# A decoder step with SSD and S5 branches: own places for the tanh of the z tiles, and group 0's gate in the other groups' steps

### Which function is being tuned?

```python
proj = rms_norm(x, g) @ lp['w_in']                # -> z | x,B,C | dt | u | gate_a | gate_b
xbc = silu(causal_conv(xbc, conv0, conv_w, conv_b))
y, ssm_new = ssd_chunked(xs, dt, a, bm, cm, ssm0) # 8 groups of 8 heads
y = y + xs * d_ssm
y = y.reshape(bsz, L, D_INNER) * silu(z)          # the gate
y_a = rms_norm(y, norm_ssm) @ w_ssm_out
y_b = s5_branch(u, ...)                           # S5, GELU, GLU projection
merged = sigmoid(g_a) * y_a + sigmoid(g_b) * y_b
x = x + rms_norm(merged @ w_out); x = x + rms_norm(swiglu(rms_norm(x)))
```

### What was edited?

The tanh of the z tiles gets four places of its own, at the start of `xdt`, in place of two in `craw`. So `z_tanh` no longer waits for the convolution's last output or for the product two tiles back, and `conv_in` no longer waits for the products; `z_tanh` waits instead until the third intra-chunk product of the group before (`y2_ready`) has read `xdt`. And in group 0 step 23 (the gate) is done together with step 22 at t = 23, so that the steps 24 to 26 come at t = 24 to 26, as in the other groups; the store that had been put behind group 0 (step 26) now comes at t = 26.

```diff
--- before.py
+++ after.py
@@ -155,8 +155,8 @@
     return g * 7 + ((C_IT1 - 28) // RING + t // RING)
 
 
-STEPS0 = {8: (2, 3), 9: (4, 5), 10: (6,), 11: (7, 8), 12: (9, 10), 13: (11, 12), **{t: (t - 1,) for t in range(14, 25)},
-          25: (24,), 26: (25,), 27: (27,)}
+STEPS0 = {8: (2, 3), 9: (4, 5), 10: (6,), 11: (7, 8), 12: (9, 10), 13: (11, 12), **{t: (t - 1,) for t in range(14, 23)},
+          23: (22, 23), 24: (24,), 25: (25,), 26: (26,), 27: (27,)}
 
 
 H0_PRODUCTS = {12: 0, 14: 2, 16: 4, 18: 6}
@@ -252,7 +252,7 @@
     h0, at = sb("h0", [P, DB, 512], F32, at)
     bdx, _ = sb("bdx", [32, DB, HEADS], F32, used["yb"][0])
     cth = craw[:, :, 3:3 + XO]
-    th = craw[:, :, 3:3 + T]
+    th = xdt[:, :, :].rearrange("p c n -> p (c n)")[:, 0:4 * T].rearrange("p (k t) -> p k t", k=4)
 
 
     at = ssd_at
@@ -519,7 +519,6 @@
                     group_chunk(t, 0)
                 for x in STEPS0[t]:
                     side_dmas(x, 0, True, True)
-            side_dmas(26, 0, True, True)
 
             def iteration(g):
                 for t in range(28):
@@ -800,8 +799,6 @@
                 act.wait_ge(multiplied, c_last + 1)
                 wait(act, "conv_tapped", n * 18 + 3 * (k - 1))
                 wait(act, "conv_out", n * 6 + (k - 1))
-                if k < 2:
-                    wait(act, "z_done", n * 4)
                 b = k % 2
                 src = acc_of(par, 8 + k // 2)[k % 2]
                 copy(craw[:, b, 3:3 + SEQ], src[:, 0:SEQ])
@@ -820,10 +817,8 @@
 
             def z_tanh(k, n, c_last, par):
                 act.wait_ge(multiplied, c_last + 1)
-                wait(act, "z_done", n * 4 + (k - 1))
-                if k < 2:
-                    act.wait_ge(sem("conv_out"), n * 6 + 6)
-                nc.scalar.activation(th[:, k % 2, :], acc_of(par, 11 + k // 2)[k % 2][:, 0:T], ACT.Tanh, scale=0.5).then_inc(sem("z_tanh"), 1)
+                wait(act, "y2_ready", n)
+                nc.scalar.activation(th[:, k, :], acc_of(par, 11 + k // 2)[k % 2][:, 0:T], ACT.Tanh, scale=0.5).then_inc(sem("z_tanh"), 1)
 
             def seg_exp(c, g):
                 act.wait_ge(sem("seg_clamped"), g * 3 + (c + 1))
@@ -1312,7 +1307,7 @@
 
             def z_silu(k, n, parn, par):
                 dve.wait_ge(sem("z_tanh"), n * 4 + (k + 1))
-                stt(zs[:, parn, k, :], th[:, k % 2, :], 1.0, acc_of(par, 11 + k // 2)[k % 2][:, 0:T],
+                stt(zs[:, parn, k, :], th[:, k, :], 1.0, acc_of(par, 11 + k // 2)[k % 2][:, 0:T],
                     ALU.add, ALU.mult).then_inc(sem("z_done"), 1)
 
             def ya_add(og, m, c_last, pair):
```

### What does the profiler show before the change?

One profiled execution on the slowest core, in us unless ns is written; L12 is line 12 of the kernel. 1 busy time (PEld: TensorE's weight loads), 2 busy tenths in 40 slices (PEclk: granted clock), 3 DMA queues, 4 the chain that ended last, 5 costly groups with the idle time before them and its releaser, 6 DMA issues.

```text
span 2407.1 us, 50052 instructions
## 1 busy us (share of the span) xinstructions
PE 2385.0 (99%) x19326; PEld 2333.5 (97%) x19326; DVE 1662.3 (69%) x3010; ACT 1076.8 (45%) x1599; POOL 42.4 (2%) x86
## 2 busy tenths in 40 slices
PE   9999999999999999999999999999999999999998
PEld 9999999999999999999999999999999999999998
DVE  7887988979888877798966655555555555544444
ACT  6553544535454444545553334543334333333332
POOL 1000000000000000000400000000000000000000
PEclk9999999999999999999999999999999999999999
DMA  7666756667576677555876766465555555565443
GB/s 211 198 206 191 230 182 208 205 197 235 179 214 195 206 245 205 151 163 152 223 214 192 199 204 197 147 181 161 163 171 162 161 169 166 165 198 167 159 159 122
DMA packets 563495, 448.34 MB, mean 186 GB/s; under 512 B 38224, under 2 KB 542640, under 8 KB 562224
## 3 DMA queue, kind: packets, MB, share of 16 engines
q1 hardware_dynamic: 553600, 431.38, 59.6%
q10 hardware_dynamic: 5904, 10.15, 1.3%
q0 software_dynamic: 3840, 4.75, 0.9%
HBM read 409.39 MB, written 36.76 MB: 185 GB/s over the span
## 4 chain that ended last, share of the span: by engine, by line
PE 94%; DVE 4%; issue 1%; ACT 1%; POOL 0%; DVEq 0%; ACTq 0%; POOLq 0%
PE acc L1992 29%; PE acc L1993 29%; PE acc L1994 29%; PE side L1979 2%; PE side L2078 1%; DVE w_lo L1250 1%; PE side L2149 1%; PE side L2130 1%; PE side L2002 0%; PE side L2266 0%; PE side L2289 0%; DVE qc L1668 0%; DVE tm L1662 0%; DVE tm L1663 0%; ACT w_hi L766 0%
## 5 line engine op out<-in xcount | busy, mean ns | idle before, releaser
L1250 DVE TENSOR_TENSOR w_lo<-raw,w_hi 128x1024 fp32r<-128x1024 f32 (+2 forms) x692 | 830.0, 1207 | 517.5 <-ACT w_hi L766 513.1
L766 ACT ACTIVATE w_hi<-raw 128x1024 fp32r<-128x1024 f32 (+2 forms) x692 | 716.2, 1044 | 907.8 <-PE acc L1994 901.2
L1992 PE MATMUL acc<-h_hi,w_hi 128*128 128x288 f32 x3472 | 1033.0, 298 | 2.7 <-DVE w_lo L1250 2.6
L1994 PE MATMUL acc<-h_hi,w_lo 128*128 128x288 f32 x3472 | 1025.6, 295 | 0.0
L1993 PE MATMUL acc<-h_lo,w_hi 128*128 128x288 f32 x3472 | 1025.4, 295 | 0.0
L1992 PEld LDWEIGHTS acc<-h_hi,w_hi 128*128 128x128 f32 x3472 | 652.6, 188 | 10.4 <-issue 3.4
L1993 PEld LDWEIGHTS acc<-h_lo,w_hi 128*128 128x128 f32 x3472 | 653.2, 188 | 1.4
L1994 PEld LDWEIGHTS acc<-h_hi,w_lo 128*128 128x128 f32 x3472 | 652.8, 188 | 0.0
L1994 PE MATMUL acc<-f_hi,w_lo 128*128 128x288 f32 x704 | 208.0, 295 | 0.0
L1993 PE MATMUL acc<-f_lo,w_hi 128*128 128x288 f32 x704 | 207.9, 295 | 0.0
L1992 PE MATMUL acc<-f_hi,w_hi 128*128 128x288 f32 x704 | 207.8, 295 | 0.0
(11 more groups left out here) (357 smaller groups left out, 2515.2 us busy)
## 6 DMA issues: line engine op xcount, KB each, us to landing
raw<-in_w_in_dram SPq DMA_DIRECT2D x512, 256.0 KB, 3.5
raw<-in_w_ffn_up_dram SPq DMA_DIRECT2D x352, 256.0 KB, 3.4
raw<-in_w_ffn_down_dram SPq DMA_DIRECT2D x160, 256.0 KB, 2.9
raw<-in_w_ssm_out_dram SPq DMA_DIRECT2D x128, 256.0 KB, 3.4
raw<-in_w_glu_dram SPq DMA_DIRECT2D x128, 256.0 KB, 3.7
h<-in_state_ssm_dram SPq DMA_DIRECT2D x32, 512.0 KB, 6.5
out_ssm_sample_dram<-h SPq DMA_DIRECT2D x32, 512.0 KB, 3.0
raw<-in_w_out_dram SPq DMA_DIRECT2D x64, 256.0 KB, 3.1
```

The lines of the kernel that those rows point to most:

```text
L766: copy = lambda out, in_, **k: nc.scalar.activation(out, in_, ACT.Copy, **k)
L1250: tt(w_lo[:, slot, 0:n], raw[:, slot, 0:n], w_hi[:, slot, 0:n].bitcast(F32), ALU.subtract).then_inc(lo_ready, 1)
L1992: mm(o_, wh, xh[:, kt, :], start=first and i == 0, stop=False)
L1994: done = mm(o_, wl, xh[:, kt, :], start=False, stop=last and i == n - 1)
```

### How fast was the old version?

| | |
|---|---|
| median of 3 runs | 2412.33 us (2412.18 to 2412.59) |
| profiled execution | 2408.88 us, span 2407.1 us |
| TensorE matmul (PE) busy | 2385.0 us, 99% of the span |
| VectorE (DVE) busy | 1662.3 us, 69% |
| ScalarE (ACT) busy | 1076.8 us, 45% |
| HBM traffic | 185 GB/s over the span |
| chain that ended last | PE 94%, DVE 4%, issue 1%, ACT 1% |

### Faster or slower?

Change in run time: -0.18%.

| | before | after |
|---|---|---|
| median, on the same chip | 2412.07 us (18 runs) | 2407.12 us (18 runs) |
| ratio, 95% interval | | 0.9982 [0.9976, 0.9989] |
| span of the profiled execution | 2407.1 us | 2404.8 us |
| TensorE busy in it | 2385.0 us | 2384.0 us |

The change makes the kernel 0.18% faster (0.11% to 0.24%), which is 4.3 us by the ratio. The forecast was 2408.4 us.

What follows compares the result with a forecast made beforehand. TensorE was taken to bound the kernel, busy 2385.0 of 2407.1 us. An SiLU 2.3 us sooner plus 1.7 us of slow clock made 4.0 us, for a forecast of 2408.4 us (0.16% faster), range 2406.6 to 2411.0.

Steps and rivals of the forecast that it cites:

- Where the time would be gained: Seam between groups 0 and 1: TensorE's longest single wait in the first 1000 us, 3.6 us, is what the change touches.
- How the wait would shrink: Seam: VectorE's 1.72 us of low parts fill 2.30 us idle; SiLU about 2.3 us sooner, about 1.3 us wait remains.
- That the freed tanh was part of it: Before the seam, 165 to 170 us: ScalarE came late because z tanh awaited the last convolution output; the change removes that.
- That the places bring nothing in the other groups: Other groups: TensorE never waits for z there, so the new tanh places bring nothing.
- The clock: Behind the seam's wait: slow clock over two 5 us stretches lost 1.7 us; a 1.3 us wait should not lower it.
- the forecast's sum of 2.3 and 1.7: Seam: SiLU about 2.3 us sooner plus 1.7 us of slow clock regained, 4.0 us in all.
- The way in which it could have been slower: Seam: gate ahead of first clamp delays later work by 1.3 us, wait grows to about 5 us, 2414 us; slower 0.06.

Runs made afterwards that it cites:

- the wait put back: Whole change, but VectorE makes group 1's second z tile's SiLU after the next pass's first weight split; 2411.37 us against 2410.5 before, ratio 1.0003 [0.9994, 1.0012].

### Why was the prediction right, and where one of its steps was not needed?

The change made the kernel 0.18% faster (ratio 0.9982, interval 0.9976 to 0.9989), and the cause lies in one place, the seam between the passes of group 0 and group 1: there TensorE waits 1.5 us for the SiLU of the second z tile instead of 3.6 us, and its clock no longer falls behind the wait. With the whole change in place but that SiLU put a little later, so that TensorE waited 4.1 us, the kernel was back at the time of the kernel before (ratio 1.0003 [0.9994, 1.0012]).

- **Where the time would be gained: right.** The prediction had TensorE as the limit and picked out the one wait of it that the change touches, 3.6 us of a span of 2407.1 us. TensorE's other waits in the first 1000 us kept their lengths: 2.0, 1.5, 1.0 and 0.6 us before and after.
- **How the wait would shrink: right in size.** It said that VectorE's 1.72 us for the low parts of y would move into a pause of 2.30 us, that the SiLU would come about 2.3 us sooner, and that 1.3 us of waiting would remain. The wait fell by 2.09 us, to 1.51 us, and VectorE was busy for all of the 5 us from 165 on, in which it had been busy for 2.70. The SiLU came 2.86 us sooner, but TensorE reached the seam 0.77 us sooner too. The 1.72 us alone would have left some 0.6 us of the pause. That went too, since ScalarE's rounding of y (1.8 us) also moved up a step: with the new steps alone ScalarE began the next high parts, for which VectorE had paused, at 167.20 us instead of 168.80.
- **That the freed tanh was part of it: not needed.** The prediction laid VectorE's pause to ScalarE, whose z tanh waited for the convolution's last output, and had the tanh's own places and the new steps work together. With the new steps of group 0 alone (its gate, and the rounding and low parts of y, one step earlier), and the tanh in its old places with its old waits, the kernel had the whole gain (ratio 0.9984 [0.9975, 0.9993], a wait of 1.22 us). With the tanh's own places alone it had none that could be measured (0.9996 [0.9987, 1.0005]): the wait came down to 2.45 us, but the low parts still stood between the two SiLUs, and the clock still fell. The tanh's wait for the convolution shrinks by itself with the new steps, from 1.93 to 0.66 us, since the rounding of y then stands in front of it on ScalarE and fills the time.
- **That the places bring nothing in the other groups: right.** TensorE waits for z at the end of no other group's pass, before or after, and without the places the kernel had the same ratio, 0.9984 against 0.9982, with intervals of some 2 us to either side.
- **The clock: right, at 1.5 us instead of 1.7.** The prediction had the slow clock behind the wait cost 1.7 us, and a wait of 1.3 us leave the clock alone. After the wait of 3.60 us the granted clock was 0.71 in the stretch from 175 to 180 us, and the chunk of 24 matmuls took 4.82 us. After 1.51 us the clock stayed at 1.00 and the chunk took 3.30 us. Of the 3.6 us that the seam gave back, 1.52 are the clock's. So the forecast's sum of 2.3 and 1.7, 4.0 us, was a little too high in both terms against this trace; the measured gain of 4.3 us has an interval of 2.7 to 5.8 us, which does not tell 3.6 from 4.0. The Trainium skill, "TensorE: Matmul & The Clock Gate", section "Wait — 56ns, not 53.3ns?", has matmuls start N / 1.2 GHz apart at the lower clock, which for 288 columns is an estimate of 240 ns; this trace agrees, with 174.73, 174.97 and 175.21 us for three that follow one another. For the higher clock it has N / 2.4 GHz and 2.5 ns, an estimate of 122.5 ns; here, where every matmul has a weight load of its own, the trace has 133 ns (22 steps from 171.78 to 174.71 us), and the measurement decides.
- **The way in which it could have been slower: not seen.** It was that the gate (the product of y and SiLU(z)), pulled ahead of VectorE's first clamp, would only move the pause. The clamp did start later (160.75 us against 159.92), but VectorE had no pause behind it that could have grown, and the second SiLU still came 2.86 us sooner (171.05 against 173.91 us).

What decided was the order of work on an in-order engine. In the kernel before, the tanh of the second z tile was done at 168.91 us, and its SiLU of 0.44 us began at 173.91 us: VectorE had first paused until 169.88 us for ScalarE's high part, and then the weight split that needs it, the low parts and a clamp stood ahead of the SiLU in the program, while TensorE had nothing to do from 170.8 us on. The Trainium skill, "TensorE: Matmul & The Clock Gate", section "Architectural detail: the array is 16× 32×32, not 1× 128×128", calls the queues of ScalarE and VectorE strict FIFO; this trace agrees, with those 5.0 us between the operand and its use.

How much of the difference in a single pair of executions belongs to the change is another matter: the two profiled ones differ by 2.3 us, where the seam gives 3.6 us, the way to it 0.8 us, and the part behind the first 1000 us takes 2.1 us back. The runs of one kernel spread over some 4 us (2404.96 to 2408.88 us after), and the intervals of the steps alone and of the places alone overlap, so the times alone tell the parts of the change apart only roughly. The seam in the trace tells them apart, and the ratios worked out from it lie in the measured intervals for all four changed kernels.

### What carries over to other kernels?

When one engine is busy nearly all the time, look for its few waits, and at each read the program of the engine it waits for backwards: what stands ahead of the awaited operation that nobody wants yet, and is there a pause one step earlier that could hold it? Taking a dependence away did not help where the engine had something else in front: here the order alone gave the whole gain, and the freed operand took the wait from 3.60 to 2.45 us, too little for the times to show. Price a wait of TensorE with what the clock does behind it, here 1.5 us on top of 3.6.

### What did the runs show of the hardware?

The clock did not follow the length of the wait in proportion. It held at 1.00 behind waits of 1.22 and 1.51 us at this seam. Behind 2.45, 3.60 and 4.14 us it went down to 1.2 GHz, and the chunk that followed took 4.83, 4.82 and 4.70 us, nearly the same each time, against 3.30 us. So the clock's share was about the same behind 2.45 us as behind 4.14 us, and a wait cut from 3.60 to 2.45 us gave none of it back. Behind 2.45 us it fell a little into the chunk: the matmuls still started 0.13 to 0.14 us apart up to 173.38 us, and 0.24 us apart from 173.55 us on.

The length of the wait does not settle it alone. All five traces have another wait of TensorE, of 1.97 to 1.98 us, for low parts at about 1190 us. Behind it the granted clock went down to 0.50 to 0.52 over two microseconds in four of them; in the fifth, with the tanh's places alone, it stayed at 1.00. That same kernel has a wait of 2.06 us that ended at 1207.26 us, and the clock fell to 0.50 behind it. And behind 36 matmuls that are one column wide, the last at about 1534 and 1539 us, the clock fell to 1.2 GHz in two traces (the whole change, and the wait put back; 0.50 and 0.55 granted over two microseconds), though they list no wait of TensorE there. In the other three it held at 1.00. The wait of 1.50 us for `uo` left it at 1.00 in all five.

One profiled execution of each kernel was read for this; how often a wait of 2.45 us costs the clock stays open. The times of the kernel with that wait spread from 2407.17 to 2412.48 us, more widely than those of the whole change; its profiled execution took 2407.73 us, one of its shorter ones, though the clock had fallen in it.
